# The low half of each expert tile of u: the second half subtracted by GpSimd

### Which function is being tuned?

```python
def block(xb):
    q = (xb @ wq).reshape(PEER_BLOCK, PEER_HEADS, 2, PEER_HALF)
    s = jnp.einsum('thsc,hskc->thsk', q, keys)
    top_s, top_i = lax.top_k(s, PEER_TOPK)
    ...
    best_s, best_c = lax.top_k(cand..., PEER_TOPK)
    e = (i1 * N_KEYS + i2)                      # 128 experts of each token
    gate = jax.nn.softmax(best_s, axis=-1)
    hid = jnp.einsum('td,tkd->tk', xb, jnp.take(u, e, axis=0))
    wgt = gate * jax.nn.gelu(hid)
    return jnp.einsum('tk,tkd->td', wgt, jnp.take(v, e, axis=0))
```

### What does the change do?

VectorE's `low_u` keeps the first half of a tile and GpSimd does the second, with a semaphore `ul2_ready` of its own; those who waited for a half wait for that half's semaphore. GpSimd now runs a loop over the 128 tiles: subtract, then issue the gathers up to a bound that needs only dot products of earlier tiles. Gathers of u begin with tile 9 of the loop. The four semaphores of the gate stores become two, which frees the number that the new one needs.

```diff
-        gate_saved = [sem(f"gate_saved{i}") for i in range(4)]
+        gate_saved = [sem(f"gate_saved{i}") for i in range(2)]
...
-        uh_ready, ul_ready = sem("uh_ready"), sem("ul_ready")
+        uh_ready, ul_ready, ul2_ready = sem("uh_ready"), sem("ul_ready"), sem("ul2_ready")
...
-                            sp_.wait_ge(ul_ready, 2 * (i - NU) + half + 1)
+                            sp_.wait_ge((ul_ready, ul2_ready)[half], i - NU + 1)
...
-                for d in range(2 * DOTS):
+                issued = 0
+                for m in range(NK):
+                    pool.wait_ge(uh_ready, 2 * (L * NK + m) + 2)
+                    tt(ul[m % 2][:, 4:8, :], uraw[m % NU][:, 4:8, :], uh[m % 2][:, 4:8, :].bitcast(F32), ALU.subtract).then_inc(ul2_ready, 1)
+                    if m >= 2 * ROWS_FROM - 1:
+                        first, end = dots_of(m // 2)
+                        upto = (first if m % 2 == 0 else (first + end) // 2) + NUG
+                        for d in range(issued, min(DOTS, upto)):
+                            row(d)
+                        issued = min(DOTS, upto)
+                for d in range(issued, 2 * DOTS):
                     row(d)
...
-                        pe.wait_ge(ul_ready, 2 * i + half + 1)
+                        pe.wait_ge((ul_ready, ul2_ready)[half], i + 1)
...
                 def low_u(m):
-                    for half in range(2):
-                        ks = slice(4 * half, 4 * half + 4)
-                        dve.wait_ge(uh_ready, 2 * (L * NK + m) + half + 1)
-                        tt(ul[m % 2][:, ks, :], uraw[m % NU][:, ks, :], uh[m % 2][:, ks, :].bitcast(F32), ALU.subtract).then_inc(ul_ready, 1)
+                    dve.wait_ge(uh_ready, 2 * (L * NK + m) + 1)
+                    tt(ul[m % 2][:, 0:4, :], uraw[m % NU][:, 0:4, :], uh[m % 2][:, 0:4, :].bitcast(F32), ALU.subtract).then_inc(ul_ready, 1)
```

More of the change, by code:

```diff
@@ L585, in load_v @@
                     if n < 2:
-                        sp_.wait_ge(ul_ready, (L + 1) * 2 * NK - 2 + 2 * n)
+                        sp_.wait_ge(ul_ready, (L + 1) * NK - 1 + n)
+                        sp_.wait_ge(ul2_ready, (L + 1) * NK - 1 + n)
                     elif n < NV:
@@ L598, in load_w @@
                         sp_.wait_ge(w_ready, L * NK + n - NV + 1)
-                    sp_.wait_ge(gate_saved[n // 32], (L + 1) * 32 * (NB - 1))
+                    sp_.wait_ge(gate_saved[n // 64], (L + 1) * 64 * (NB - 1))
                     sp_.dma_start(gs[n % NV], gate_d[:, n, :]).then_inc(gs_gf_in[n % NV], 16)
@@ L1468, in gates @@
                         if i > 0:
-                            for q in range(4):
-                                act.wait_ge(gate_saved[q], 32 * (L * (NB - 1) + b))
+                            for q in range(2):
+                                act.wait_ge(gate_saved[q], 64 * (L * (NB - 1) + b))
                     act.wait_ge(gmat_done, i + 1)
@@ L1477, in save_gates @@
                     act.wait_ge(gmat_out, (L * NB + b + 1) * GB)
-                    act.dma_start(gate_d[:, 16 * q:16 * q + 16, b * BLK:(b + 1) * BLK], stage[:, 16 * q:16 * q + 16, :]).then_inc(gate_saved[q // 2], 16)
+                    act.dma_start(gate_d[:, 16 * q:16 * q + 16, b * BLK:(b + 1) * BLK], stage[:, 16 * q:16 * q + 16, :]).then_inc(gate_saved[q // 4], 16)
                 high_u(0, 0)
```

### What does the profiler show before the change?

How to read it: one execution, slowest core, us unless ns; L and a number is a source line. 1 busy time by engine, 2 the same in 40 slices (tenths; PEclk the granted TensorE clock), 3 DMA queues, 4 the chain that set the end, 5 groups by cost and what they waited for, 6 DMA issues and landing times.

```text
span 3779.8 us, 66681 instructions
## 1 busy us (share of the span) xinstructions
PE 3547.0 (94%) x24958; PEld 3223.0 (85%) x24958; DVE 2996.5 (79%) x6623; ACT 1707.9 (45%) x3141; POOL 1018.9 (27%) x776
## 2 busy tenths in 40 slices
PE   8889999898999999999998999989989899999997
PEld 7878898888989888888897779989989898888886
DVE  6865559988889799999678646698888897999886
ACT  4422313764938533333444223238567394333333
POOL 3200341222323233333232004222222242333332
PEclk9988999999999999999999979999999999999998
DMA  3200237798897899999221003477979888999982
GB/s 126 62 2 3 74 99 242 255 305 296 287 346 270 303 372 365 366 362 364 81 79 51 3 3 92 129 244 262 340 269 307 299 286 324 369 367 365 363 293 66
DMA packets 511934, 858.82 MB, mean 227 GB/s; under 512 B 37600, under 2 KB 328960, under 8 KB 510592
## 3 DMA queue, kind: packets, MB, share of 16 engines
q1 hardware_dynamic: 312160, 430.30, 32.8%
q0 software_dynamic: 92416, 336.17, 25.6%
q10 hardware_dynamic: 107040, 88.10, 7.0%
HBM read 763.53 MB, written 90.89 MB: 226 GB/s over the span
## 4 chain that ended last, share of the span: by engine, by line
PE 75%; DVE 12%; DMA 7%; ACT 2%; issue 2%; DVEq 1%; POOL 0%; ACTq 0%; SPq 0%
PE ps L1127 28%; PE ps L722 10%; PE ps L1056 10%; DMA expert_inputs<-m 7%; PE ps L728 5%; PE ps L1093 5%; PE ps L1059 5%; DVE m L2129 2%; PE ps L857 2%; DVE m L2140 1%; PE ps L743 1%; PE ps L867 1%; PE ps L870 1%; DVE m L2022 1%; DVE m L2024 1%
## 5 line engine op out<-in xcount | busy, mean ns | idle before, releaser
L1127 PE MATMUL ps<-m,m 128*128 128x512 f32 x4608 | 1063.9, 393 | 7.8 <-DVE m L2196 7.8
L1127 PEld LDWEIGHTS ps<-m,m 128*128 128x128 f32 x4608 | 866.3, 188 | 205.2 <-issue 8.4
L1056 PE MATMUL ps<-m,m 128*128 128x384 f32 x4096 | 831.3, 345 | 25.4 <-ACT m L1433 24.8
L1056 PEld LDWEIGHTS ps<-m,m 128*128 128x128 f32 x4096 | 722.2, 192 | 33.4 <-ACT m L1433 31.9
L684 POOL DMA_INDIRECT m<-in_u,m x320 | 353.3, 1104 | 1015.1 <-DVE m L2140 867.2
L684 POOL DMA_INDIRECT m<-in_v,m x320 | 363.0, 1134 | 748.1 <-DVE ps L2208 549.7
L1521 ACT ACTIVATE m<-m 128x1024 fp32r<-128x1024 f32 x256 | 271.2, 1060 | 628.2 <-PE ps L1127 627.3
L1059 PE MATMUL ps<-m,m 128*128 128x384 f32 x2048 | 454.5, 344 | 60.2 <-DVE m L2129 60.1
L722 PE MATMUL ps<-m,m 128*128 128x272 f32 x3648 | 475.2, 292 | 27.4 <-ACT m L1198 19.1
L722 PEld LDWEIGHTS ps<-m,m 128*128 128x128 f32 x3648 | 466.9, 190 | 30.7 <-issue 25.0
L1426 ACT ACTIVATE m<-m 128x512 fp32r<-128x512 f32 x512 | 318.2, 624 | 272.2 <-PE ps L1059 203.5
(11 more groups left out here) (289 smaller groups left out, 4060.5 us busy)
## 6 DMA issues: line engine op xcount, KB each, us to landing
m<-in_ut SPq DMA_DIRECT2D x512, 256.0 KB, 5.2
m<-in_v SPq DMA_DIRECT2D x256, 512.0 KB, 6.1
expert_inputs<-m ACTq DMA_DIRECT2D x256, 192.0 KB, 4.3
m<-expert_inputs SPq DMA_DIRECT2D x256, 192.0 KB, 6.2
gate_matrix<-m ACTq DMA_DIRECT2D x32, 1024.0 KB, 13.5
m<-gate_matrix SPq DMA_DIRECT2D x256, 128.0 KB, 5.0
m<-in_w_in SPq DMA_DIRECT2D x44, 512.0 KB, 3.7
m<-in_wq SPq DMA_DIRECT2D x32, 512.0 KB, 3.8
```

The costliest lines, as they stand in the source:

```text
L1056: mm(ps[:, j, 0:DT], uh[j][:, k, :], x_[:, k, :], start=(k == 0 and x_ is xh), stop=False)
L1127: last = mm(ps[:, 2 * t + a, :], lhs[s][:, t * BLK:(t + 1) * BLK], rhs[s][:, a * 512:(a + 1) * 512], start=(n + w == 0), stop=(n == NK - 1 ...
```

### How fast was the old version?

| | before |
|---|---|
| median of 3 runs | 3778.32 us |
| the profiled execution, its span | 3779.8 us |
| busy: PE, DVE, ACT, POOL | 94%, 79%, 45%, 27% |
| the first expert pass of layer 0 | about 563 to 1257 us |
| 697 to 804 us (gate matrices built): PE, DVE, POOL busy, DMA share | 105.18, 95.39, 33.12 us of 107; 0.84 |
| 1050 to 1100 us (gate matrices stored): the same | 48.07, 39.66, 12.76 us of 50; 1.07 |
| 2710 to 2740 us (the same work in layer 1) | 28.96, 25.55, 6.88 us of 30; 1.07 |
| 1125 to 1149 us (last steps of a route) | 15.44, 22.77, 3.44 us of 24; 0.51 |
| gathers issued by GpSimd, 560 to 1280 us | 160 of 1.10 us each |

### Faster or slower?

New time over old: 1.0021, so close to no change.

The kernel became slower by a fifth of a per cent: median 3788.31 us (19 runs, 3781.27 to 3794.5) against 3780.46 us for the kernel before (19 runs, 3770.37 to 3790.7). The ratio is 1.0021, 95% interval 1.0012 to 1.003. The profiled executions have spans of 3779.8 and 3787.9 us.

A forecast was written before the change was run, and what follows sets the result against it. Four limits take turns: TensorE's matmuls, gate building on TensorE, DMA-bound gate stores, and VectorE in routing. Per layer 17 us saved less 2 us, 30 us for two layers, gave 3748 us, range 3730 to 3768.

The forecast's parts named there:

- the change takes one of the two subtractions from VectorE, 0.6 us a tile: In the first expert pass of both layers, moving one subtraction to GpSimd frees VectorE of 0.6 us a tile.
- 28 tiles of 0.6 us: Per layer: 16 tiles of first route, four of its earlier steps, four ending each later route; 17 us saved.
- Where VectorE sets the pace: Only the routing stretches belong to VectorE; relief of 0.6 us a tile comes through there, 17 us a layer.
- the 85 us ahead of the first gate matrices: First-route stretch said to hold 16 tiles, 5.3 us each, with VectorE busy for 77.87 us.
- Nothing comes back where TensorE or the DMA engines are full.: Back-to-back matmuls, gate-matrix building and stretches that also store gate matrices were to gain no time from the change.
- The way to the other side: DMA-bound stretches: late gathers hold up dots and TensorE, half a microsecond for some 64 tiles; near 3800 us, slower chance 0.06.
- The 2 us taken off for the start of the gathers: Deduction of 2 us from a layer's saving, as five gather issues now stand ahead of a subtraction.
- GpSimd's own time: GpSimd's half subtraction estimated at 1.3 us; with gathers busy under 4 us a tile, result ready before TensorE asks.

### Why was the prediction wrong?

**The main cause.** GpSimd and VectorE don't run beside each other freely. Once a subtraction runs on GpSimd, VectorE's instructions with two inputs in SBUF stand still until it ends, and so does its tensor_scalar. With GpSimd's 256 subtractions left out, and the rest of the changed kernel kept, it took 3727.31 us; with them 3788.31 us. So the subtractions cost 61 us on GpSimd, more than the relief of 52 us that they gave VectorE (3779.71 less 3727.31), and the kernel ended 8 us behind. Between these two kernels VectorE's busy time for the same instructions rose from 2844.0 to 2983.4 us. The other ways in which the subtractions could cost time are small: TensorE waited for GpSimd's result 6.3 us in all, and VectorE for gathered rows 1.0 us (3.5 before the change).

The Trainium skill has the cause on the page "SBUF — State Buffer", section "Who interferes with whom": the two engines share a pair of ports, a VectorE instruction with two SBUF inputs contends with a GpSimd instruction that reads SBUF, not with one that only writes, and the blocked one waits for the whole instruction. The traces agree: a 1.23 us multiplication took 2.15 us and ended 1.08 us behind GpSimd's subtraction, and in place of GpSimd's subtraction a fill, which reads nothing, left VectorE's subtraction at 697 ns, where a copy brought it to 740 and the subtraction to 911. The same section of the Trainium skill says that tensor_reduce doesn't contend on this chip, and that tensor_scalar can run in a mode that takes both port pairs. With both the traces agree: the longest of the large reductions took 1223 ns, and the tensor_scalar rose from 347 to 406 ns beside the subtractions, and to 468 ns beside fills done three times over, which held nothing that reads two inputs.

**The step that failed** is "the change takes one of the two subtractions from VectorE, 0.6 us a tile", with 28 tiles of 0.6 us as the sum. It took GpSimd's 1.3 us as free so long as GpSimd had room for it, and VectorE's other instructions as unchanged. Over the two passes the move would have freed VectorE of 152.5 us (2996.5 less 2844.0), and 139 of them went into hold-ups (2983.4 less 2844.0). Where VectorE sets the pace it lost more than it gained: in the first route (from the first matmul of the pass to the first gate matrices) its busy time rose from 126.8 to 129.4 us though it had 29 instructions fewer, and the route grew from 137.0 to 139.7 us, where I had it shrink by 12. The busy times of that stretch in three kernels (behind the window come its length and the busy times of TensorE, its weight loads, VectorE, ScalarE and GpSimd; layer 0): before,

```profile
562.40:699.40 137.00, 118.70 (x720) 113.00 (x721) 126.77 (x404) 53.96 (x90) 23.32 (x21) 0.99 0.72 239
```

the changed kernel,

```profile
563.70:703.40 139.70, 122.72 (x721) 117.85 (x722) 129.41 (x375) 53.80 (x90) 60.13 (x48) 0.95 0.71 234
```

and with GpSimd's subtraction left out:

```profile
556.00:681.80 125.80, 117.25 (x720) 112.83 (x721) 110.27 (x375) 53.91 (x90) 23.54 (x21) 0.99 0.78 264
```

TensorE's granted clock (the third figure from the end) also fell here, from 0.99 to 0.95, but it doesn't explain the loss. In layer 1 both kernels had 0.95 over the same stretch, before the change and after it, and the changed one was again longer, by 1.9 us:

```profile
2432.60:2570.20 137.60, 122.12 (x721) 117.01 (x722) 126.78 (x404) 53.93 (x90) 23.35 (x21) 0.95 0.71 238
...
2440.90:2580.40 139.50, 122.72 (x720) 117.92 (x721) 129.04 (x377) 53.87 (x90) 59.84 (x48) 0.95 0.70 235
```

**Where VectorE sets the pace** was read rightly: without the hold-ups the first route shrinks by 11.2 and 12.9 us, for the 12 us forecast (20 tiles of 0.6). One count was slightly off: the 85 us ahead of the first gate matrices hold 15 tiles of 24 matmuls (360), not 16, which is 0.6 us a layer.

**"Nothing comes back where TensorE or the DMA engines are full."** Half right. The building of gate matrices kept its 101 to 104 us a block in the kernel without GpSimd's subtraction. The later routes (the stretches between gate matrices, of which 16 tiles each also store them) became 10.3 and 16.8 us shorter there, where I had counted 4.8. So the relief is worth 52 us, not 30, and this term of the sum was too small. With GpSimd's new loop but both halves on VectorE the later routes were already 4.9 us shorter in both layers. Why, or whether that is mere scatter between executions, stays open: that kernel's time didn't show it (ratio 0.9991, interval 0.998 to 1.0002).

**In the building of gate matrices the change did harm**, where I expected none: the three blocks of a layer took 312.4 and 310.4 us for 307.6. The tensor_scalar of the one-hot operands is held there. The timeline of the changed kernel in the last block of layer 0:

```profile
1204.21 2.68 DVE L2160 TENSOR_SCALAR m<-m,m 128x128 f32<-128x128 f32 x4
1204.73 1.28 POOL L690 TENSOR_TENSOR m<-m,m 128x512 fp32r<-128x512 f32 x1
```

Four of them took 2.68 us there and 1.11 us where GpSimd was idle.

**The way to the other side** that I named, gathers late behind a subtraction that waits for ScalarE, didn't happen: in the changed kernel VectorE idled ahead of its dot products for 11.2 us in all, 1.0 of it for gathered rows, where it was 13.7 and 3.5 before. With GpSimd's new loop and VectorE doing both halves the kernel took 3777.77 us. The 2 us taken off for the start of the gathers weren't seen either; the first route then took 136.9 and 137.5 us, as before.

**GpSimd's own time** was sized rightly: 1.35 us for 1.3, and TensorE waited little for it (6.3 us in both passes).

**What stays open:** in the two profiled executions only 2.4 us of the 8.1 lie in the two passes; 5.7 lie in stretches where both kernels have the same instructions. The stretch ahead of the first pass alone took between 556.0 and 564.8 us in the profiled kernels, so one pair of traces can't place the last few microseconds.

### What carries over to other kernels?

Moving elementwise work from VectorE to GpSimd isn't off-loading by itself: GpSimd's instruction has to be priced with the VectorE time that it holds up, which here was some 70 us for 173 us of subtractions in a pass. Before such a move, look at what VectorE runs beside it. Here the reduction, and dot products with the second input in PSUM, were never held, while instructions with two inputs in SBUF and the tensor_scalar were. One input alone is no safeguard: where both engines subtracted the half, casts of at most 0.41 us before the change took up to 1.79 us. Of the instructions with two inputs in SBUF a fill, which reads no SBUF, held none, but it held the tensor_scalar. Done once a tile it was nearly free (3732.4 us for 3727.31 without it), as it seldom met a tensor_scalar. After such a change compare the mean and the maximum of VectorE's unchanged instructions first, as they tell a hold-up at once.

### What else the runs showed of the hardware

- VectorE can be held although its record starts ahead of GpSimd's. In the changed kernel a subtraction of 0.69 us, at 616.24 us, took 3.36 us, with two of GpSimd's at 616.53 and 617.75 us:

```profile
616.24 3.36 DVE L2138 TENSOR_TENSOR m<-m,m 128x512 fp32r<-128x512 f32 x1
...
617.75 1.29 POOL L690 TENSOR_TENSOR m<-m,m 128x512 fp32r<-128x512 f32 x1
```

  It ended at 619.60, 0.56 us behind the end of the second (619.04), so it let both go first and did nearly all of its work behind them. GpSimd had been issuing a gather when VectorE's record began.
- The hold goes the other way too. GpSimd's subtraction, 1.29 us in the median, took 2.29 us when a dot product of VectorE's with both inputs in SBUF had started 0.09 us ahead of it. The dot product was not held itself (1.21 us); the next one, which started under the subtraction, was:

```profile
3047.51 1.21 DVE L2149 CUSTOM_DVE_ANT_0 m<-m,m 128x1024 f32<-128x1024 f32 x1
3048.66 2.31 DVE L2149 CUSTOM_DVE_ANT_0 m<-m,m 128x1024 f32<-128x1024 f32 x1
...
3047.60 2.29 POOL L690 TENSOR_TENSOR m<-m,m 128x512 fp32r<-128x512 f32 x1 [0.62 <-ACT m L1437]
```

- A drain on GpSimd right behind a gather cost 5.0 us in the mean (1122.0 us in 224 waits), one with no gather in between 0.11 us. Two drains and two further fills a tile made the kernel some 650 us longer than with the single fill.
- On 128x512 fp32 GpSimd took, in the mean, 0.53 us for a fill, 0.72 us for a copy and 1.35 us for a subtraction; VectorE's subtraction takes 0.69 us.
